# Input projection of a sparse attention layer: norm weights moved from a GpSimd product to the bf16 keys, power split in two, index weights loaded earlier

### What does this kernel compute?

```python
def rms_norm(x, g):
    xf = x.astype(F32)
    return xf * lax.rsqrt(jnp.mean(xf * xf, axis=-1, keepdims=True) + EPS) * g

def dsa_project(h, w_in, q_gain, k_gain):
    z = h @ w_in                                        # 1024 -> 1860
    q, k, v, qi, ki, wi = jnp.split(z, ...)             # 8x128, 2x128, 2x128, 4x64, 64, 4
    q = rms_norm(q.reshape(B, T, 8, 128), q_gain)
    k = rms_norm(k.reshape(B, T, 2, 128), k_gain)       # k, v and ki are outputs too
    return q, k, v, qi, ki, wi

# layer 0, mixer: index scores, the best 256 keys of each query, attention over them
score  = sum_h wi[h] * relu(qi[h] . ki)
logits = (q . k) * 128 ** -0.5 + bias                   # on the selected keys
y = softmax(logits) @ v @ w_out
# then: x += mixer(norm(x)); x += square(relu(norm(x) @ w1)) @ w2; layer 1: retention and the same MLP
```

### Which lines change?

The 128x1280 product R10 on GpSimd and its operand g10 are gone. Only the key norm weights are applied to the keys, by two scalar_tensor_tensor operations that take the power as a scalar per token. The bf16 keys of the 16 prompt tiles carry the query norm weights and the factor 128 ** -0.5 in addition (gqs), and the queries are multiplied by their power alone, broadcast along the 128 elements of a head. For the sample tile, whose queries meet cached keys, the queries take gqs in a second VectorE product and the keys are copied as before. The power on GpSimd is two instructions, first the 2 key columns, then the 8 query columns. The load of Wix is issued in the loop at the fifth tile instead of behind it.

```diff
--- before.py
+++ after.py
@@ -222,6 +222,9 @@
         if c + 6 < NT:
             sp.wait_ge(*E.n_h[0](c + 2))
             load(c + 6)
+        if c == 4:
+            sp.wait_ge(*E.bias_ps.last())
+            sp.dma_start(out=k.Wix[:], in_=k.d_w_att_in.rearrange("(kc p) n -> p kc n", p=128)[:, :, 1536:ATT_IN]).then_inc(*E.wix_in.up(0))
         dk, dv, di = out_rows(k, c)
         n, s = rows(c), c % 4
         sp.wait_ge(*E.p_vo(c))
@@ -230,8 +233,6 @@
         sp.dma_start(out=di, in_=k.io[s][0:n, 256:320]).then_inc(*E.p_out[s].up(c, 1))
         sp.wait_ge(*E.p_ko(c))
         sp.dma_start(out=dk, in_=k.ko[s][0:n, :]).then_inc(*E.p_out[s].up(c, 2))
-    sp.wait_ge(*E.bias_ps.last())
-    sp.dma_start(out=k.Wix[:], in_=k.d_w_att_in.rearrange("(kc p) n -> p kc n", p=128)[:, :, 1536:ATT_IN]).then_inc(*E.wix_in.up(0))
     for s in range(4):
         sp.wait_ge(*E.p_out[s].last())
 
@@ -257,19 +258,16 @@
     g.wait_ge(*ch.now())
     for c in range(3):
         rstd_pool(k, 0, c)
-    g.wait_ge(*E.p_g10(0))
     for c in range(NT + 1):
         if c:
             b, n = c - 1, rows(c - 1)
             g.wait_ge(*E.p_red(b))
             g.tensor_scalar(out=k.ss10e[0:n, :], in0=k.ss10[0:n, :], scalar1=EPS, scalar2=None, op0=ALU.add).then_inc(*ch.up())
-            g.wait_ge(*ch.now())
-            g.tensor_tensor(out=k.rs10[0:n, :], in0=k.ss10e[0:n, :], in1=k.mhalf[0:n, :], op=ALU.pow).then_inc(*E.p_rs.up(b))
-            g.wait_ge(*E.p_rs(b))
             if b:
                 g.wait_ge(*E.p_qn(b - 1))
-            g.tensor_tensor(out=k.R10[0:n], in0=k.g10[0:n], in1=k.rs10[0:n, :].unsqueeze(2).to_broadcast([n, 10, 128]),
-                            op=ALU.mult).then_inc(*E.p_R.up(b))
+            g.wait_ge(*ch.now())
+            g.tensor_tensor(out=k.rs10[0:n, 8:10], in0=k.ss10e[0:n, 8:10], in1=k.mhalf[0:n, 8:10], op=ALU.pow).then_inc(*E.p_rsk.up(b))
+            g.tensor_tensor(out=k.rs10[0:n, 0:8], in0=k.ss10e[0:n, 0:8], in1=k.mhalf[0:n, 0:8], op=ALU.pow).then_inc(*E.p_rs.up(b))
         if c + 3 < NT:
             rstd_pool(k, 0, c + 3)
 
@@ -307,9 +305,7 @@
     v.tensor_copy(out=k.rbh[:], in_=k.rbd[:]).then_inc(*E.bias_w.up(1))
     v.wait_ge(*E.bias_w(1))
     v.tensor_tensor(out=k.rbl[:], in0=k.rbd[:], in1=k.rbh[:], op=ALU.subtract).then_inc(*E.bias_w.up(2))
-    v.tensor_scalar(out=k.g10[:, 0:8, :], in0=k.qkg[:, 0:128].unsqueeze(1).to_broadcast([128, 8, 128]), scalar1=128.0 ** -0.5, scalar2=None,
-                    op0=ALU.mult)
-    v.tensor_copy(out=k.g10[:, 8:10, :], in_=k.qkg[:, 128:256].unsqueeze(1).to_broadcast([128, 2, 128])).then_inc(*E.p_g10.up(0))
+    v.tensor_scalar(out=k.gqs[:], in0=k.qkg[:, 0:128], scalar1=128.0 ** -0.5, scalar2=None, op0=ALU.mult).then_inc(*E.p_gq.up(0))
     v.wait_ge(*E.cst_in(0))
     v.tensor_copy(out=k.identb[:], in_=k.identf).then_inc(*E.ident.up(0))
     ch = k.dve_chain
@@ -525,22 +521,37 @@
 
     def scale(c):
         n, s, qb = rows(c), c % 4, 4 * (c % 2)
-        v.wait_ge(*E.p_R(c))
+        v.wait_ge(*E.p_rsk(c))
         v.wait_ge(*E.p_kr(c))
         if c >= 4:
             v.wait_ge(*E.p_out[s](c - 4, 2))
-        v.tensor_tensor(out=k.ko[s][0:n, :], in0=k.kraw[c % 2][0:n, :], in1=k.R10[0:n, 8:10, :].rearrange("p h d -> p (h d)"),
-                        op=ALU.mult).then_inc(*E.p_ko.up(c))
+        for g in range(2):
+            last = v.scalar_tensor_tensor(out=k.ko[s][0:n, g * 128:(g + 1) * 128], in0=k.kraw[c % 2][0:n, g * 128:(g + 1) * 128],
+                                          scalar=k.rs10[0:n, 8 + g:9 + g], in1=k.qkg[0:n, 128:256], op0=ALU.mult, op1=ALU.mult)
+        last.then_inc(*E.p_ko.up(c))
         if c >= 2:
             v.wait_ge(*E.p_ktr(c - 2))
         v.wait_ge(*E.p_ko(c))
-        v.tensor_copy(out=k.kbf[c % 2][0:n, :], in_=k.ko[s][0:n, :]).then_inc(*E.p_kb.up(c))
+        if c < 16:
+            v.tensor_tensor(out=k.kbf[c % 2][0:n, :].rearrange("p (g d) -> p g d", g=2), in0=k.ko[s][0:n, :].rearrange("p (g d) -> p g d", g=2),
+                            in1=k.gqs[0:n, :].unsqueeze(1).to_broadcast([n, 2, 128]), op=ALU.mult).then_inc(*E.p_kb.up(c))
+        else:
+            v.tensor_copy(out=k.kbf[c % 2][0:n, :], in_=k.ko[s][0:n, :]).then_inc(*E.p_kb.up(c))
         if c:
             v.wait_ge(*E.p_qtr(c - 1))
-        v.tensor_tensor(out=k.qn[0:n, :], in0=k.psall[0:n, qb * 512:qb * 512 + 1024], in1=k.R10[0:n, 0:8, :].rearrange("p h d -> p (h d)"),
-                        op=ALU.mult).then_inc(*E.p_qn.up(c))
+        v.wait_ge(*E.p_rs(c))
+        z = k.psall[0:n, qb * 512:qb * 512 + 1024].rearrange("p (h d) -> p h d", h=8)
+        rs = k.rs10[0:n, 0:8].unsqueeze(2).to_broadcast([n, 8, 128])
+        qn = k.qn[0:n, :].rearrange("p (h d) -> p h d", h=8)
+        if c < 16:
+            v.tensor_tensor(out=qn, in0=z, in1=rs, op=ALU.mult).then_inc(*E.p_qn.up(c))
+        else:
+            v.tensor_tensor(out=k.q32[:], in0=z, in1=rs, op=ALU.mult).then_inc(*E.p_q32.up(0))
+            v.wait_ge(*E.p_q32(0))
+            v.tensor_tensor(out=qn, in0=k.q32[:], in1=k.gqs[0:n, :].unsqueeze(1).to_broadcast([n, 8, 128]), op=ALU.mult).then_inc(*E.p_qn.up(c))
 
     v.wait_ge(*E.gn_in(0))
+    v.wait_ge(*E.p_gq(0))
     for c in range(2):
         hn(c)
     bias_evac_dve(k)
@@ -2173,8 +2184,8 @@
     k.Win = p.take("Win", [128, 8, ATT_IN], BF16)
     k.xs = p.ring("xs", 4, [128, D], F32)
     k.sq = p.take("sq", [128, 10, 128], F32)
-    k.R10 = p.take("R10", [128, 10, 128], F32)
-    k.g10 = p.take("g10", [128, 10, 128], F32)
+    k.q32 = p.take("q32", [NS, 8, 128], F32)
+    k.gqs = p.take("gqs", [128, 128], F32)
     k.qn = p.take("qn", [128, D], BF16)
     p = Arena(nc, kv, kv + 3 * 8192)
     k.ko = p.ring("ko", 4, [128, 256], F32)
@@ -2287,7 +2298,9 @@
     E.n_h = chained(nc, "n_h", 4, t17)
     E.n_tp = chained(nc, "n_tp", 4, t17)
     E.n_ev = chained(nc, "n_ev", 4, t17)
-    E.p_g10 = Event(nc, "p_g10", [0])
+    E.p_gq = Event(nc, "p_gq", [0])
+    E.p_q32 = Event(nc, "p_q32", [0])
+    E.p_rsk = Event(nc, "p_rsk", t17)
     E.p_q = Event(nc, "p_q", t17)
     E.p_kv = Event(nc, "p_kv", t17)
     E.p_ix = Event(nc, "p_ix", t17)
@@ -2300,7 +2313,6 @@
     E.p_ib = Event(nc, "p_ib", t17)
     E.p_red = Event(nc, "p_red", t17)
     E.p_rs = Event(nc, "p_rs", t17)
-    E.p_R = Event(nc, "p_R", t17)
     E.p_ko = Event(nc, "p_ko", t17)
     E.p_kb = Event(nc, "p_kb", t17)
     E.p_qn = Event(nc, "p_qn", t17)
```

### What did one profiled run look like?

One profiled execution on the slowest core, in us unless ns is written; L12 is line 12 of the kernel. 1 busy time (PEld: TensorE's weight loads), 2 busy tenths in 40 slices (PEclk: granted clock), 3 DMA queues, 4 the chain that ended last, 5 costly groups with the idle time before them and its releaser, 6 DMA issues.

```text
span 2806.9 us, 47529 instructions; the slowest of 8 cores (2790.6 to 2806.9 us)
## 1 busy us (share of the span) xinstructions
PE 2335.0 (83%) x14780; PEld 1159.5 (41%) x14780; DVE 1750.9 (62%) x3151; ACT 1214.8 (43%) x1856; POOL 615.8 (22%) x1045
## 2 busy tenths in 40 slices
PE   5884533667677799999999798897998989999999
PEld 3442311434444444444444343343433434444444
DVE  2555988787766553565559566575665654566557
ACT  2554877878777625111214333343443336211110
POOL 2652354232333300000001132222232320000000
PEclk9996655778899899999999899999999998999999
DMA  7312220333345381112312136437345353111203
GB/s 138 83 42 69 84 46 13 64 61 61 65 73 90 72 189 23 31 31 36 56 31 52 46 121 153 111 106 158 113 136 124 117 143 61 31 31 31 46 1 124
DMA packets 114898, 214.64 MB, mean 76 GB/s; under 512 B 8832, under 2 KB 47232, under 8 KB 114656
## 3 DMA queue, kind: packets, MB, share of 16 engines
q0 software_dynamic: 57536, 98.36, 20.6%
q1 hardware_dynamic: 57120, 113.23, 12.7%
HBM read 252.37 MB, written 49.17 MB: 107 GB/s over the span
## 4 chain that ended last, share of the span: by engine, by line
PE 63%; DVE 12%; issue 10%; ACT 6%; POOL 4%; DMA 4%; POOLq 1%; DVEq 0%; ACTq 0%; SPq 0%
PE psall L1408 16%; PE psall L1435 16%; PE psall L1740 7%; PE psall L1726 4%; PE psall L1829 3%; PE psall L1321 2%; DMA Win<-w_att_in 2%; ACT junk L949 1%; PE psall L388 1%; PE psall L746 1%; PE psall L723 1%; ACT pT L910 1%; PE psall L724 1%; DVE stb L2029 1%; POOL rs L267 1%
## 5 line engine op out<-in xcount | busy, mean ns | idle before, releaser
L1435 PE MATMUL psall<-W,U 128*128 128x512 bf16 (+1 forms) x2176 | 476.2, 379 | 0.0
L1408 PE MATMUL psall<-HQ,W 128*128 128x512 bf16 (+1 forms) x2560 | 463.3, 343 | 0.2 <-ACT R L1461 0.2
L1517 DVE SCALAR_TENSOR_TENSOR x<-psall,nrs,x 128x512 f32<-128x512 f32 (+1 forms) x544 | 405.2, 750 | 58.0 <-PE psall L1435 3.9
L1461 ACT ACTIVATE R<-psall 128x512 bf16<-128x512 f32 (+1 forms) x320 | 160.9, 521 | 620.7 <-PE psall L1408 619.4
L1496 DVE TENSOR_TENSOR U<-R 128x512 bf16<-128x512 bf16 (+1 forms) x320 | 116.2, 377 | 345.1 <-ACT R L1461 341.0
L1408 PEld LDWEIGHTS psall<-HQ,W 128*128 128x128 bf16 x2560 | 216.9, 98 | 248.7 <-issue 9.4
L1435 PEld LDWEIGHTS psall<-W,U 128*128 128x128 bf16 (+1 forms) x2176 | 211.5, 99 | 252.3 <-issue 7.2
L1122 DVE TENSOR_SCALAR_CACHE_REDUCE junk<-acc,b_mid 128x640 bf16<-128x640 f32 (+6 forms) x168 | 237.3, 1412 | 31.0 <-POOL b_mid L994 11.4
L949 ACT ACTIVATE junk<-acc,b_mid 128x768 bf16<-128x768 f32 (+6 forms) x168 | 228.7, 1361 | 36.5 <-POOL b_mid L1004 17.7
L746 PE MATMUL psall<-Vall,pT 128*128 128x129 bf16 x1088 | 96.3, 236 | 82.6 <-ACT pT L910 57.3
L910 ACT ACTIVATE pT<-psall 128x1024 bf16<-128x1024 f32 (+1 forms) x144 | 139.0, 971 | 42.7 <-PE psall L724 28.1
(11 more groups left out here) (279 smaller groups left out, 3730.0 us busy)
## 6 DMA issues: line engine op xcount, KB each, us to landing
stb<-st_in SPq DMA_DIRECT2D x64, 512.0 KB, 4.7
r_s<-stb SPq DMA_DIRECT2D x64, 512.0 KB, 3.2
W<-w_mlp_in POOLq DMA_DIRECT2D x16, 1024.0 KB, 12.5
W<-w_mlp_out POOLq DMA_DIRECT2D x16, 1024.0 KB, 8.5
xs<-x_p SPq DMA_DIRECT2D x16, 512.0 KB, 4.4
x<-x_p SPq DMA_DIRECT2D x16, 512.0 KB, 8.5
RT<-rot SPq DMA_DIRECT2D x16, 512.0 KB, 6.0
y_p<-x SPq DMA_DIRECT2D x16, 512.0 KB, 2.7
```

Of the source, the lines that this page charges most:

```text
L1408: last = pe.matmul(k.ps[u % 4][:, 0:n], lhsT=k.W1[w1_slot(l, fg)][:, kc, ffc * 128:(ffc + 1) * 128], rhs=k.HQ[:, kc, t0:t0 + n], start=(kc ...
L1435: last = pe.matmul(k.ps[4 + u % 4][0:n, :], lhsT=k.U[fg % 2][:, j, cols(c)], rhs=k.W2[fg % 3][:, j, half * 512:(half + 1) * 512], start=(j ...
L1461: act.activation(out=k.R[u % 2][:, 0:n], in_=k.ps[u % 4][:, 0:n], func=AF.Relu).then_inc(*E.u_r.up(l, fg, ffc, ti))
L1517: v.scalar_tensor_tensor(out=half_of(k, c, half), in0=k.ps[4 + u % 4][0:n, :], scalar=k.nrs[0:n, c:c + 1], in1=half_of(k, c, half), op0=AL ...
```

### What were the times without the change?

| | us |
|---|---|
| median of 3 runs | 2898.47 |
| lowest, highest | 2808.67, 7523.95 |
| the profiled execution, its own time | 2807.98 |
| its span, slowest core | 2806.9 |
| spans of the eight cores | 2790.6 to 2806.9 |
| busy over the whole span: TensorE, VectorE, ScalarE, GpSimd | 2335.0 (83%), 1750.9 (62%), 1214.8 (43%), 615.8 (22%) |

### Faster or slower?

New time over old: 0.9884, so faster.

The changed kernel took 2775.77, 2776.29 and 2779.51 us. The ratio to the kernel before is 0.9884, with a 95% interval of 0.9855 to 0.9913: about 33 us, or 1.2%, less. Three executions took far longer than the others of the same kernel, with nothing changed between them, and are left out of the comparison (7523.95 and 2898.47 us before, 5918.37 us after).

The account below looks back on a forecast made before the run. The prediction took GpSimd's serial path as the bound, with TensorE's own 7.8 us a tile next. Gains of 29 (tiles) + 3 (last tile) + 4 (index weights) = 36 us from 2808 gave 2773 us, range 2759 to 2794.

Parts of the forecast that it names:

- The mechanism: Input projection: GpSimd's 2.33 us product with the weights, behind its power, delays VectorE's key and query scaling and keeps TensorE waiting.
- the wait for the index weights: End of the projection: index weights land before their matmuls ask, taking away 4.4 us of waiting, booked as 4 us.
- the gain of the tiles: Input projection: loop from about 10.4 to about 8.2 us, taken as 1.8 us a tile over 16 tiles, 29 us.
- The rival that GpSimd's occupancy or its disturbance of VectorE was the cost: Follow-up's rival, product back without waiting: period 9 us or more, time 2795 us or more; no chance given.
- the hedge for the clock: Projection tiles: where TensorE's clock dips remain, a tile takes up to 8.6 us instead of about 8.2.
- The cost of the split: Projection tiles: about 0.3 us for a second power, 0.3 for split key scaling and weighted copy, partly hidden under the query power.
- The last tile: Sample tile: product gone and reduction earlier, but one more 1.2 us product for the sample queries; 3 us less.
- The pass-through: Stages after the projection: they begin when it ends, so the gain should pass through; no loss was booked.

### Why was the prediction right in its mechanism and wrong in three of its terms?

The prediction was 2773 us (2759 to 2794), as 2808 less 36. The changed kernel took 2774.5 to 2779.5 us in four executions, and the ratio of 0.9884 is about 33 us. Counted from the median that stood before, 2898.47 us, the same 2773 us would be a gain of 4.3%, which is not what the prediction meant: it gave a change within 2% a chance of 0.91, and nothing in the profile bore out more. Against the lowest time before it forecast 1.3%, and 1.2% was measured.

The mechanism was right. Three terms of the sum were not: the wait for the index weights, booked at 4 us, where 2.0 were there to be had; the loss behind the projection, put at nothing, where 6.9 us did not reach the end; and the gain of the tiles, 29 us, where about 33 were measured.

**The main cause, as forecast: the product stood on the serial path.** The prediction said that the path from GpSimd's power over its 2.33 us product to VectorE's scaling kept TensorE waiting. In the kernel before, VectorE's key scaling stood idle until the product was done:

```profile
...
154.63 0.43 DVE L532 TENSOR_TENSOR ko<-kraw,R 128x256 f32<-128x256 f32 x1 [4.61 <-POOL R L271]
...
```

With the product put back on that path, and all else as changed, the kernel took 2821.97 us; with the same product in the same place but nobody waiting for it, 2776.96; without it, 2774.49. That the key scaling waits for it is worth 45 us (2821.97 less 2776.96), its mere execution 2.5 (4.8 at the end of the projection). The 45 us also contain that the key scaling has to wait for the power of the queries; in a kernel without the product, where keys and queries both wait for one power, that cost 8.2 us (2782.68 less 2774.49). The rest, some 37 us, is the product and the 0.37 us by which the two powers together are longer than the one. The rival that GpSimd's occupancy or its disturbance of VectorE was the cost is ruled out but for those 2.5 to 4.8 us.

**The period of a tile: right direction, gain taken too small.** The prediction took 1.8 us a tile over 16 tiles, 29 us. Measured on the slowest core of each kernel, the power of one tile follows that of the tile before after 10.23 us before and 7.91 us after, over the 14 tiles in the middle: 2.3 us a tile, 32 us. (The cores of the kernel before lie between 10.08 and 10.23 us, those of the changed one at 7.90 or 7.91.) TensorE's own work of 7.8 us had been read rightly as the next bound: it is busy 96% of the middle of the projection. The step that failed was the hedge for the clock: the prediction took 8.2 us without dips of TensorE's granted clock and up to 8.6 with them. There were none left, and 8.2 was 0.3 too long as well. What the key work saves by running beside the power of the queries shows in the kernel with one power for both, where a tile took 8.34 us. In the stretch from 75 to 157 us the granted clock was 1.00 on all eight cores, that is TensorE's upper level of 2.4 GHz, where six of the eight had 0.92 or 0.93 before. There each dip stood behind a wait for the keys of 1.7 to 2.6 us, though not every such wait had a dip behind it. And the dips had cost little while GpSimd and VectorE held the loop: core 5 of the kernel before had the clock at 1.00 from 75 to 116 us. The lines are the timeline of its TensorE, then its window: length, busy us and count of TensorE, its weight loads, VectorE, ScalarE and GpSimd, then the granted clock, the DMA share and GB/s.

```profile
...
102.19 0.27 PE L406 MATMUL psall<-identb,kbf 128*128 128x128 bf16 x2 [1.73 <-DVE kbf L537]
...
103.21 0.61 PE L416 MATMUL psall<-identb,qn 128*128 128x128 bf16 x8 [0.59 <-DVE qn L540]
...
112.27 0.27 PE L406 MATMUL psall<-identb,kbf 128*128 128x128 bf16 x2 [1.73 <-DVE kbf L537]
...
113.30 0.61 PE L416 MATMUL psall<-identb,qn 128*128 128x128 bf16 x8 [0.59 <-DVE qn L540]
...
```

```profile
...
75.00:116.00 41.00, 31.50 (x216) 17.16 (x214) 21.92 (x45) 22.20 (x40) 26.29 (x21) 1.00 0.32 83
...
```

It still needed 10.09 us a tile, against 10.23 on core 7 with its dips. At full clock it waited 1.73 us for the keys in every tile, core 7 about 2.0 us in every second one.

**The cost of the split: right in sum, wrong in its parts.** The prediction had about 0.3 us for a second power. The two took 1.71 + 1.63 us against 2.97, 0.37 more. But the power over 2 columns (for the keys) cost more than the one over 8 (for the queries). Late in the projection, with no norm product of VectorE beside it, the same instruction took 0.73 us:

```profile
...
178.02 0.73 POOL L269 TENSOR_TENSOR rs<-ss10e,mhalf 128x2 f32<-128x2 f32 x1
...
```

and the power over 10 columns in the kernel before was shorter there too, 1.99 instead of 2.97 us:

```profile
...
210.41 1.99 POOL L267 TENSOR_TENSOR rs<-ss10e,mhalf 128x10 f32<-128x10 f32 x1
...
```

In the middle tiles VectorE's norm product of 1.28 us (both inputs in SBUF) starts 0.15 us before the power, and the power is 1.0 us longer, before and after the change alike. The Trainium skill (GPSIMD Engine Reference, section 1, Specifications) states that GpSimd shares its SBUF interfaces with VectorE, with contention from VectorE instructions that have two SBUF inputs; for the norm product the trace agrees, 1.71 against 0.73 us. For two smaller ones it does not, and here the measurement decides: the key scaling and the weighted copy, both with two SBUF inputs, run beside the power over 8 columns, and neither side is longer. The key scaling takes 0.61 us there and 0.61 us in the kernel with one power, where no power runs beside it; the power takes 1.63 us, where 0.73 us for 2 columns and 1.99 for 10 would make about 1.7 for 8 (an estimate). With one power in place of two the kernel took 2782.68 us instead of 2774.49 and its projection ended 6.7 us later: the split more than earns its 0.37 us back by letting the key work run beside the query power.

**The last tile.** Forecast were 3 us. From the EPS addition of the last prompt tile to that of the sample tile it took 9.06 us before and 6.84 after, and from there to the last query copy 8.1 and 6.3: 4.1 us, in spite of the second query product.

**The index weights: a step that failed.** The prediction took 4.4 us of waiting from the trace of the slowest core and booked 4. But the eight cores waited 0 to 4.8 us. The early load alone, put into the old kernel, cut the gap between the last query copy of the projection and the index matmuls from 7.3 to 5.3 us in the mean, and taken out of the changed kernel it widened it by 0.4 us. In the whole time neither can be seen (2808.37 us for the old kernel with the early load, 2777.82 for the changed one with the late load). A wait on one core was taken for a wait of the kernel.

**The pass-through: the largest term missed.** The prediction let the whole gain pass and had no term for a loss. The projection ended 37.4 us earlier and the gap behind it shrank by 2.0, together 39.4 us; the mean span was 32.5 us shorter, so 6.9 us did not reach the end. With the early load in both kernels the index matmuls began 35.8 us earlier and the mean span was 33.2 us shorter; with the late load in both kernels it was 38.0 and 33.3 us. The missing us lie in later stages, whose code did not change. The retention stage took 735.4 us in the kernel before, but 738.4 in the old kernel with nothing but the early load, and 737.6 to 739.2 in the changed kernel and its four variants. So the 2.2 us (737.6 less 735.4) do not come from the changed projection; most likely they are the spread between executions, but there is one profiled execution of each kernel, which cannot show it. The attention stage took 756.8 us on the first four cores and 762.6 on the last four before, and 762.0 and 756.9 with the early load alone. Counted from the first index matmul on, it took 752.4 us in the kernel before and 754.1 with the early load alone, 756.9 in the changed kernel and 755.3 in it with the late load, 754.6 with the product back and nobody waiting, 756.9 with one power, and 756.2 with the product back on the path, where the projection was the longest of all. So an early end of the projection does not explain a longer attention stage, and with shifts of 5 us between the halves of the chip a cause for the 4.5 us (756.9 less 752.4) is not shown; it stays open. How much is spread can be seen from four further executions, of which the spans of the eight cores are known: their mean was 2799.6 us for the kernel before, and 2763.1, 2763.7 and 2763.7 us for the changed one, which is 36 us shorter and not 32.5.

The terms missed in both directions, +4 and +1 us in the tiles, -2 in the index weights and -7 in the pass-through. That the total, 36 us forecast and 32.5 in the mean span, came within 4 us is in part luck.

### What carries over to other kernels?

Where an engine waits once a tile, add up the serial path from its last output to the next input it needs, and look at the engine's own work for the next bound: here an instruction of 2.33 us cost 2.5 us in all where nobody waited for it, and some 37 us, about its length in every tile, where the path ran through it. Split what a path produces by who needs it first, if the extra instruction is shorter than the work that can start beside it. Read a wait at the seam of two stages on all cores before booking it, for the slowest core shows its own. Where a gain should pass through later stages, compare these stages in both traces before taking it for granted.

### What did the runs show of the hardware that was not expected?

- A power of GpSimd over 128x2 numbers took 0.73 us alone and 1.71 us beside VectorE's norm product over 128x1024; over 128x10 it took 1.99 and 2.97 us. The surcharge was 1.0 us whatever the width. It followed the time that the two ran together: over the traces of all cores, 0.95 us together made the power 0.80 us longer, 1.1 us made it 1.0 longer, and 0.63 us (a power over 8 columns in the last prompt tiles) 0.50 longer. The key scaling and the weighted copy beside a power made nothing longer.
- It works the other way too: a VectorE copy of 128x4 numbers took 170 ns, and 703 ns when it fell together with a GpSimd product over 128x1280; it then ended 0.02 us behind the product.
- In the kernel before, six of eight cores had stretches at a lower granted clock behind waits for the keys of 1.7 to 2.6 us (mean 0.92 or 0.93 from 75 to 157 us); cores 4 and 5 went through at least five and six waits of 1.7 to 2.0 us in a row at full clock before theirs fell (mean 0.98). With waits of 0.6 us every second tile it was 1.00 on all eight.
